# An S5 layer on eight cores: input products dealt out over six turns, chunk input products first, and gate weights loaded in column quarters

## The chip, the cores and the metric

The kernel runs on one Trainium2 chip, on all 8 cores at once, with no exchange between them. Each core holds one prompt of 2048 positions and 16 sample sequences of 4 positions, so 2112 columns of 1024 features. The metric is the device time of the slowest core in microseconds; before the change it is 3047.04 (median of two runs, 3046.33 to 3047.74).

## The reference: one step of a four-layer trunk

Layers 0 and 3 mix with a chunked spatial gating MLP, layer 1 with an RG-LRU, layer 2 with S5, and each is followed by a squared-ReLU MLP of width 4096. Only the S5 mixer is touched. Cut to what matters:

```python
u = h @ w_in                                            # h = rmsnorm(x), (T, 1024)
bu = einsum('blgh,gph->blgp', u_blk, bb)                # complex, 64 groups, 64 states each
bu[:, 0] += ab * x_prev
xs = associative_scan(x[t] = ab * x[t-1] + bu[t])
y = Re(einsum('blgp,ghp->blgh', xs, c)) + d_skip * u
o_a, o_b = split(gelu(y) @ w_glu, 2)                    # w_glu (1024, 2048)
x = x + o_a * sigmoid(o_b)
```

## The kernel before

**Stages.** The program is written engine by engine: `pe_program`, `act_program`, `dve_program`, `pool_program` and `sp_program` each list their instructions in a fixed order, and counting semaphores tie them together. Nothing is scheduled by a planner. A job of TensorE that fills a PSUM bank raises `a_full` or `d_full`; ScalarE (for `a_`) or VectorE (for `d_`) empties the bank and raises `a_free` or `d_free`. Each of the two rings has four banks. `s5_a` tells the count of a named job from the table `S5_JOBS`, so TensorE and ScalarE walk the same list.

**The S5 mixer** (stage `mix2`) splits the 1024 features into 8 chunks `c` of 128 features (8 groups of 16). The time axis is taken in steps of 8 positions (`EL`), 256 steps for the prompt. For a chunk there are four kinds of TensorE work:

- `u_part(c, t)`: the input product, 8 matmuls for the 512 columns of tile t (t = 0 to 3) or the 64 of tile 4, line 796. ScalarE copies the result into `c_uc[c]` (line 1628 or 1631).
- `v_chunk(c)`: what each step of 8 adds to the states, 64 matmuls of 32 rows for the prompt (line 1159) and 32 for the samples (line 1168), with the weights `c_bb`. It takes all four VectorE banks.
- `chunk(c)` on VectorE: rotates these sums by a table (lines 2340 to 2347, six operations), scans them (line 2353, eight) and rotates back into the states `c_sp` (lines 2361 to 2364, four). The last four wait until TensorE has finished the y of the chunk before, which reads the same `c_sp`. The last of them raises `s_sp`.
- `y_chunk(c)`: six groups of output positions, (7,6), (5,4), 3, 2, 1, 0. Each group has an **input side** (line 1184: 15, 11, 4, 3, 2 and 1 matmuls on `c_uc`) and a **state side** (lines 1193 and 1201, 128 and 32 matmuls in all, on `c_sp` and `c_ss`). ScalarE writes gelu of the result over `c_uc[c]` (lines 1650, 1653).

**Order.** TensorE does the inputs of chunks 0 to 2 and v of 0 and 1 first, and then eight turns c = 0 to 7. Turn c holds the five input products of chunk c + 3 (turns 0 to 4), then v of chunk c + 1 (turns 1 to 6), then y of chunk c. In y the six groups follow one another, each with its input side and then its state side. Turn 7 has, ahead of y, the first seven of the eight matmuls of three gate sums (`gate_a`, line 1145). Ahead of the turns, the sums of squares of tiles 3 and 4 (`norm`) stand behind the fourth and the fifth input product.

**Weights.** GpSimd issues the big weight loads (line 521), two transfers of 1 MB a block. Block 23, the first half of `w_glu`, goes into the slot of `w_in` and so waits for the last input product; block 24, the second half, goes over the normed inputs, `c_Wb`. Both are issued in turn 5 of GpSimd's own loop, ahead of its small operations for chunk 5. Block 25, the first of the MLP behind, is issued when the last `s_sp` is there. SyncE issues, per chunk, the tables `c_tab` (1 MB), the weights `c_kc` of y (0.75 MB) and `c_bb` of v (0.5 MB), and when the last state is there the two outputs `sre_p` and `sim_p` (line 744), whose 4096 numbers each go out one by one.

Of the kernel before, what the change touches and what calls it, by code (L numbers as in the profile page):

```python
# [88 lines left out]
U_TILES = {c: [2, 3, 0, 1, 4] if c == 7 else [0, 1, 2, 3, 4] for c in range(8)}  # L89
S5_JOBS = [("u", 0, 0), ("u", 0, 1), ("u", 1, 0), ("u", 1, 1), ("norm", 3), ("u", 0, 2), ("norm", 4), ("u", 1, 2),  # L90
           ("u", 0, 3), ("u", 0, 4), ("v", 0), ("x0", 0), ("x0", 1), ("u", 1, 3), ("u", 1, 4)]
S5_JOBS += [("u", 2, t) for t in U_TILES[2]] + [("v", 1)]
# [41 lines left out]
def build():  # L134
# [72 lines left out]
    s_stage = sem("s_stage")  # L207
    s_sq, s_rs, s_xn = sem("s_sq"), sem("s_rs"), sem("s_xn")
# [320 lines left out]
    def pool_s5():  # L529
# [4 lines left out]
        for c in range(8):  # L534
            if c == 5:
                pool_weights(23, 25)
# [253 lines left out]
    def pe_program():  # L790
# [330 lines left out]
        def s5():  # L1121
# [52 lines left out]
            def y_chunk(c):  # L1174

                pe.wait_ge(s_wt[c % 2], 16 * (c // 2 + 1))
                for js in ((7, 6), (5, 4), (3,), (2,), (1,), (0,)):
                    bk = A.fill()
                    n = NB if len(js) == 2 else NBS
# [7 lines left out]
                    if js[0] == 7:  # L1187
                        pe.wait_ge(s_sp, c + 1)
# [32 lines left out]
            for t in U_TILES[2]:  # L1221
# [3 lines left out]
            for c in range(8):  # L1225
                if c < 5:
                    for t in U_TILES[c + 3]:
                        u_part(c + 3, t)
                if 0 < c < 7:
                    v_chunk(c + 1)  # L1230
                if c == 7:
# [11 lines left out]
            for oc in range(3):  # L1243
                gate_a(Wa_, 0, oc, banks[oc], 7, 8).then_inc(d_full, 1)
            Wb_ = w_ready(wb0 + 2)
            for T in range(5):
                for oc in range(8):
                    if T > 0 or oc > 2:
                        bk = Dr.fill()
                        gate_a(Wa_, T, oc, bk, 0, 8).then_inc(d_full, 1)  # L1250
                        assert Dr.k == s5_gate(8 * T + oc)
                    bk = A.fill()
# [52 lines left out]
    def act_program():  # L1305
# [315 lines left out]
        def s5():  # L1621
# [37 lines left out]
            u_part(1, 0)  # L1659
            u_part(1, 1)  # L1660
# [4 lines left out]
            u_part(0, 2)  # L1665
            norm_rt(M0[st] + 4, 64)
            table(GELU)
            u_part(1, 2)
# [7 lines left out]
            for t in U_TILES[2]:  # L1676
                u_part(2, t)
            v_samples(1)
            for c in range(8):
                if c < 5:  # L1680
                    for t in U_TILES[c + 3]:
                        u_part(c + 3, t)
                if 0 < c < 7:
                    v_samples(c + 1)
                y_chunk(c)
# [803 lines left out]
```

## Time and profile before

| | us |
|---|---|
| median of the runs | 3047.04 |
| the profiled execution | 3044.6 |
| its slowest core (core 4), first to last instruction | 3043.6 |
| the other cores | 3023.8 to 3040.0 |

The profile is of one execution, read on core 4, in microseconds from that core's first instruction. In that core S5 runs from 1542 to 1852, of which the turns are 1576 to 1726. "Granted clock" is TensorE's: 1.00 stands for 2.4 GHz and 0.50 for 1.2 GHz. An idle time that ends with "issue" is one at whose end the profile shows no semaphore.

### The profile page before, as it was taken

Reading aid. Unit: us, or ns where it says so; the run is one execution under the profiler, and the core shown is the slowest. Engines: PE = TensorE matmul, PEld = TensorE weight load, DVE = VectorE, ACT = ScalarE, POOL = GpSimd, SP = SyncE. Lnnn points to the kernel's source line nnn. Section 1 sums busy time; section 2 is a strip of 40 time slices with the busy share of each in tenths; the row PEclk is TensorE's granted clock in tenths of the full one; section 3 lists DMA queues with packets and bytes.
Section 4 is the critical chain, followed back from the end, with each engine's and each line's share of the span. In section 5 each row is a group of like instructions: output and inputs, shape, how many; then the busy total and the mean of one; then the engine's idle time right before and its main releaser. Section 6 shows DMA issues by size and latency. Waiting matters only on the chain.

```text
span 3043.6 us, 48317 instructions; the slowest of 8 cores (3023.8 to 3043.6 us)
## 1 busy us (share of the span) xinstructions
PE 2825.9 (93%) x17527; PEld 1384.1 (45%) x17778; DVE 1475.8 (48%) x2743; ACT 1355.2 (45%) x2262; POOL 134.0 (4%) x207
## 2 busy tenths in 40 slices
PE   6898999999788799999999799999999999999997
PEld 3444444444233344444456444444444444444444
DVE  2644464744789635665578564312214653212225
ACT  4535344333899653344443125343245435333353
POOL 1000000000000000000013100000000000000000
PEclk8999999999899899999999899999999999999998
DMA  9205032242000523232024914113123013113002
GB/s 190 57 1 90 14 75 50 70 79 48 2 1 1 85 33 67 52 73 52 32 101 136 103 11 84 29 28 56 28 49 56 1 25 63 29 28 56 1 1 115
DMA packets 90509, 157.73 MB, mean 52 GB/s; under 512 B 28684, under 2 KB 33060, under 8 KB 88232
## 3 DMA queue, kind: packets, MB, share of 16 engines
q0 software_dynamic: 48576, 92.54, 19.3%
q1 hardware_dynamic: 41704, 62.09, 6.8%
q8 instruction: 149, 2.44, 0.3%
q14 instruction: 80, 0.66, 0.1%
HBM read 218.25 MB, written 28.88 MB: 81 GB/s over the span
## 4 chain that ended last, share of the span: by engine, by line
PE 79%; DVE 8%; issue 6%; ACT 4%; DMA 2%; DVEq 0%; POOL 0%; ACTq 0%; another core or an unknown queue 0%; SPq 0%; POOLq 0%
PE ps L796 72%; PE ps L1145 2%; DMA W<-w_in_a 2%; PE ps L1184 1%; DVE p_tab L1781 1%; PE ps L1193 1%; DVE xn_l_t L1756 1%; PE ps L800 1%; DVE p_tt L1781 1%; DVE xc L2253 1%; DVE p_tab L1787 1%; ACT L1313 1%; DVE x L1768 1%; PE ps L1159 1%; PE ps L954 0%
## 5 line engine op out<-in xcount | busy, mean ns | idle before, releaser
L796 PE MATMUL ps<-hb_l,W 128*128 128x512 bf16 (+1 forms) x5025 | 927.8, 342 | 29.9 <-DVE x L1768 18.6
L796 PE MATMUL ps<-xn_l_t,W 128*128 128x512 bf16 (+1 forms) x5036 | 935.2, 342 | 18.2 <-ACT rl L1376 5.1
L1768 DVE TENSOR_TENSOR x<-ps,x 128x512 f32<-128x512 f32 (+1 forms) x720 | 422.6, 597 | 1009.7 <-PE ps L796 1007.2
L1376 ACT ACTIVATE rl<-ps 128x512 f32<-128x512 f32 (+1 forms) x640 | 331.8, 518 | 917.0 <-PE ps L796 916.0
L796 PEld LDWEIGHTS ps<-hb_l,W 128*128 128x128 bf16 x5120 | 433.3, 98 | 512.9 <-issue 35.2
L796 PEld LDWEIGHTS ps<-xn_l_t,W 128*128 128x128 bf16 x5120 | 436.0, 98 | 502.7 <-issue 24.0
L1381 ACT ACTIVATE hb_l<-rl 128x512 bf16<-128x512 f32 (+1 forms) x640 | 355.7, 556 | 60.0 <-ACT rl L1376 1.5
L796 PE MATMUL ps<-xnT,W 128*128 128x512 bf16 (+1 forms) x1258 | 237.1, 348 | 16.3 <-DVE x L1768 5.3
L1317 ACT ACTIVATE sq<-x 128x4096 bf16<-128x4096 f32 (+5 forms) x51 | 136.6, 2678 | 122.3 <-DVE x L1768 44.0
L796 PEld LDWEIGHTS ps<-xnT,W 128*128 128x128 bf16 x1280 | 111.0, 101 | 140.2 <-issue 23.6
L1756 DVE SCALAR_TENSOR_TENSOR xn_l_t<-x,gains,rs 128x512 bf16<-128x512 f32 (+1 forms) x160 | 92.9, 653 | 144.6 <-ACT rs L1331 144.6
L796 PE MATMUL ps<-W,xnT 128*128 128x512 bf16 (+1 forms) x528 | 121.9, 385 | 10.3 <-DVE xnT L1756 8.6
L796 PE MATMUL ps<-xnTb,W 128*128 128x512 bf16 x502 | 118.2, 393 | 9.5 <-ACT xc L1549 6.2
L521 POOL DMA_DIRECT2D W<-w_ff x64 | 47.8, 755 | 1527.7 <-PE ps L796 1057.3
L1313 ACT ACT_TABLE_LOAD x63 | 80.8, 1283 | 39.0 <-PE ps L796 38.1
L1483 ACT ACTIVATE u<-ps 128x512 f32<-128x512 f32 (+1 forms) x80 | 40.4, 521 | 118.8 <-PE ps L796 118.7
L796 PE MATMUL ps<-sq,onesb 128*128 128x512 bf16 (+1 forms) x353 | 77.4, 365 | 15.4 <-ACT sq L1317 8.9
L796 PEld LDWEIGHTS ps<-xnTb,W 128*128 128x128 bf16 x512 | 51.2, 101 | 75.2 <-issue 21.0
L796 PEld LDWEIGHTS ps<-W,xnT 128*128 128x128 bf16 (+1 forms) x544 | 53.2, 100 | 70.4 <-issue 13.8
L796 PE MATMUL ps<-y,W 128*128 128x512 bf16 (+1 forms) x312 | 70.1, 373 | 9.7 <-DVE y L2261 4.1
L1145 PE MATMUL ps<-c_u,W 128*128 128x512 bf16 (+1 forms) x320 | 64.3, 344 | 10.9 <-issue 7.5
L2085 DVE TENSOR_TENSOR tmp<-ps,bsB 128x1024 f32<-128x1024 f32 x32 | 39.2, 1224 | 59.2 <-PE ps L954 58.1
(254 smaller groups left out, 2150.7 us busy)
## 6 DMA issues: line engine op xcount, KB each, us to landing
W<-w_ff POOLq DMA_DIRECT2D x64, 1024.0 KB, 12.7
xin<-xp SPq DMA_DIRECT2D x16, 512.0 KB, 6.4
W<-w_in_a POOLq DMA_DIRECT2D x8, 1024.0 KB, 13.5
t_scr<-p_tab SPq DMA_DIRECT2D x8, 1024.0 KB, 4.1
c_tab<-t_scr SPq DMA_DIRECT2D x8, 1024.0 KB, 6.8
y_p<-yo SPq DMA_DIRECT2D x16, 512.0 KB, 3.0
c_kc<-w_scr SPq DMA_DIRECT2D x8, 768.0 KB, 4.4
W<-w_out_a POOLq DMA_DIRECT2D x4, 1024.0 KB, 13.6
```

The lines of the kernel that those rows point to most:

```text
L521: pool.dma_start(out=w_tile(k)[:, 4 * hh:4 * hh + 4, :], in_=src[:, 4 * hh:4 * hh + 4, :]).then_inc(s_w[k % 4], 16)
L796: ins = pe.matmul(out, lhsT=l_, rhs=r_, start=(i == 0), stop=(i == n - 1))
L1145: ins = pe.matmul(s5_cols(ps[:, bk, :], T), lhsT=Wa[:, fc, oc * 128:(oc + 1) * 128], rhs=s5_g(T, fc), start=(fc == 0), stop=(fc == 7), ski ...
L1313: act.preload_act_table_set(name)
L1317: ins = act.activation(out=sq[:, first:last, :n], in_=x[:, first:last, t0:t0 + n], func=AF.Square)
L1376: act.activation(out=rl[:, :w], in_=ps[:, bk, :w], func=AF.Relu).then_inc(a_free, 1)
L1381: act.activation(out=f_hb[l][n % 2][:, fc, :w], in_=rl[:, :w], func=AF.Square).then_inc(s_h, 1)
L1483: act.activation(out=(g_u[:, fc, :w] if t < 4 else g_u4[:, fc, :]), in_=ps[:, bk, :w], func=AF.Gelu).then_inc(a_free, 1)
L1756: ins = dve.scalar_tensor_tensor(out[:, c, :], x[:, c, t0:t0 + n], gain[:, c:c + 1], rs[m % 2][:, :n], ALU.mult, ALU.mult)
L1768: dve.tensor_tensor(x[:, oc, t0:t0 + w], ps[:, bk, :w], x[:, oc, t0:t0 + w], ALU.add).then_inc(d_free, 1)
L1781: own(dve.tensor_tensor(out, a, b, ALU.mult))
L2085: ins = dve.tensor_tensor(g_tmp[:, :, :cn], pm, g_bs[:, :, :cn], ALU.add)
```

## The change

1. The input products of chunks 3 to 7, which were dealt chunk by chunk to turns 0 to 4, are dealt tile by tile to turns 0 to 5 (3, 3, 3, 3, 4 and 4 large tiles, the 64-column tile behind the tile 3 of its chunk).
2. In a turn v stands ahead of the input products.
3. In y the input sides of the first four groups are done together, then comes the wait for the states, then the state sides of these four; groups 1 and 0 stay as they were.
4. Block 23 is loaded in four column quarters of 0.5 MB, in GpSimd's turns 1, 2, 4 and 6, each as soon as the columns that it overwrites have had their last use. Block 24 moves from turn 5 to turn 6 of GpSimd, and waits for the input product (7, 1).
5. Turn 7 prepares four gate sums, not three, and the first sum of the second half is begun ahead of the last gelu.
6. Ahead of the turns both sums of squares move forward by two input products.

```diff
+U_REST = [(c, t) for c in range(3, 8) for t in ([2, 0, 1, 3] if c == 7 else [0, 1, 2, 3])]
+U_TURN, _k = [], 0
+for _n in (3, 3, 3, 3, 4, 4, 0, 0):
+    U_TURN.append([])
+    for _c, _t in U_REST[_k:_k + _n]:
+        U_TURN[-1] += [(_c, _t), (_c, 4)] if _t == 3 else [(_c, _t)]
+    _k += _n
...
 for _c in range(8):
-    if _c < 5:
-        S5_JOBS += [("u", _c + 3, t) for t in U_TILES[_c + 3]]
     if _c > 0 and _c < 7:
         S5_JOBS += [("v", _c + 1)]
+    S5_JOBS += [("u", *_j) for _j in U_TURN[_c]]
     S5_JOBS += [("y", _c)]
...
-                s, v = block_read({14: 12, 23: 22, 24: 22, 26: 23}.get(k, k - 4))
+                s, v = block_read({14: 12, 24: 21, 26: 23}.get(k, k - 4))
                 pool.wait_ge(s, v)
+            if k == 24:
+
+                pool.wait_ge(a_full, s5_a("u", 7, 1))
...
+    def pool_glu_quarter(n):
+
+        src = wblocks[23].rearrange("(kc p) f -> p kc f", p=128)
+        cols = slice(256 * n, 256 * n + 256)
+        pool.wait_ge(a_full, s5_a("u", 2 * n + 1, 4))
+        pool.dma_start(out=W[:, 0, :, cols], in_=src[:, :, cols]).then_inc(s_wg if n < 2 else s_w[3], 16)
...
         for c in range(8):
-            if c == 5:
-                pool_weights(23, 25)
+            if c in (1, 2, 4):
+                pool_glu_quarter({1: 0, 2: 1, 4: 2}[c])
+            if c == 6:
+                pool_weights(24, 25)
+                pool_glu_quarter(3)
...
-                for js in ((7, 6), (5, 4), (3,), (2,), (1,), (0,)):
+                js_ = ((7, 6), (5, 4), (3,), (2,), (1,), (0,))
+                bks = []
+
+                def inputs_part(js):
                     bk = A.fill()
+                    bks.append(bk)
...
-                    if js[0] == 7:
-                        pe.wait_ge(s_sp, c + 1)
+
+                def state_part(bk, js):
...
+                for js in js_[:4]:
+                    inputs_part(js)
+                pe.wait_ge(s_sp, c + 1)
+                for n_, js in enumerate(js_):
+                    if n_ >= 4:
+                        inputs_part(js)
+                    state_part(bks[n_], js)
+
             u_part(0, 0)
             u_part(0, 1)
+            norm(M0[st] + 3, 512)
             u_part(1, 0)
             u_part(1, 1)
-            norm(M0[st] + 3, 512)
+            norm(M0[st] + 4, 64)
             u_part(0, 2)
-            norm(M0[st] + 4, 64)
...
                 if c == 7:
 
+                    pe.wait_ge(s_wg, 32)
                     Wa_ = w_ready(wb0 + 1)
-                    banks = [Dr.fill() for m in range(3)]
-                    for oc in range(3):
+                    banks = [Dr.fill() for m in range(4)]
+                    for oc in range(4):
                         gate_a(Wa_, 0, oc, banks[oc], 0, 6)
...
+            Wb_ = w_ready(wb0 + 2)
+            b_bank = A.fill()
+            gate_a(Wb_, 0, 0, b_bank, 0, 7)
             pe.wait_ge(a_free, s5_a("y", 7))
-            for oc in range(3):
+            gate_a(Wa_, 0, 0, banks[0], 7, 8).then_inc(d_full, 1)
+            gate_a(Wb_, 0, 0, b_bank, 7, 8).then_inc(a_full, 1)
+            for oc in range(1, 4):
                 gate_a(Wa_, 0, oc, banks[oc], 7, 8).then_inc(d_full, 1)
```

TensorE, turn 2, before (`c_xn` is the normed input of a tile, `c_u` the inputs of a chunk, `c_bb` the weights of v, `c_kc` those of y, `c_sp` and `c_ss` the states):

```order
L796 MATMUL ps<-c_xn_147,W 128x512 x8
L796 MATMUL ps<-c_xn_148,W 128x512 x8
L796 MATMUL ps<-c_xn_149,W 128x512 x8
L796 MATMUL ps<-c_xn_150,W 128x512 x8
L796 MATMUL ps<-c_xn_151,W 128x64 x8
L1159 MATMUL ps<-c_u_155,c_bb 128x256 x64
L1168 MATMUL ps<-c_u_155,c_bb 128x16 x32
L1184 MATMUL ps<-c_u_154,c_kc_166 128x256 x15
L1193 MATMUL ps<-c_sp,c_kc_166 32x256 x32
L1184 MATMUL ps<-c_u_154,c_kc_166 128x256 x11
L1193 MATMUL ps<-c_sp,c_kc_166 32x256 x32
```

The same turn now:

```order
L1178 MATMUL ps<-c_u_155,c_bb 128x256 x64
L1187 MATMUL ps<-c_u_155,c_bb 128x16 x32
L815 MATMUL ps<-c_xn_149,W 128x512 x8
L815 MATMUL ps<-c_xn_150,W 128x512 x8
L815 MATMUL ps<-c_xn_151,W 128x64 x8
L815 MATMUL ps<-c_xn_147,W 128x512 x8
L1207 MATMUL ps<-c_u_154,c_kc_166 128x256 x26
L1207 MATMUL ps<-c_u_154,c_kc_166 128x272 x7
L1216 MATMUL ps<-c_sp,c_kc_166 32x256 x80
L1224 MATMUL ps<-c_ss,c_kc_166 32x16 x8
```

Four large input products became three, v moved to the front, where it follows on the state side of the turn before, and 33 matmuls of the input side now stand together ahead of the first state product.

GpSimd, between its operations for chunk 5 and chunk 6, now (before, both halves of `w_glu`, as rows of `128x4x1024 x2`, stood one chunk earlier, and nothing stands here):

```order
L570 TENSOR_TENSOR c_Xp<-c_Xp,c_l 128x4
L530 DMA c_Wb<-w_glu 128x4x1024 x2
L538 DMA W<-w_glu 128x8x256
L562 CAST c_ss<-c_X_168 128x64 x2
L564 TENSOR_TENSOR c_Xp<-c_wre,c_tab_171 128x4
```

The second half and the last quarter of the first half are issued here, 2.5 MB where 4 MB were.

## Rows read from the trace of the kernel before

**Rows 1.** The page: busy time and chain by engine, and an instruction queue.
```profile
PE 2825.9 (93%) x17527; PEld 1384.1 (45%) x17778; DVE 1475.8 (48%) x2743; ACT 1355.2 (45%) x2262; POOL 134.0 (4%) x207
PE 79%; DVE 8%; issue 6%; ACT 4%; DMA 2%; DVEq 0%; POOL 0%; ACTq 0%; another core or an unknown queue 0%; SPq 0%; POOLq 0%
q8 instruction: 149, 2.44, 0.3%
```
**Rows 2.** Stretches: us, busy of PE, PEld, DVE, ACT, POOL, clock, DMA share, GB/s.
```profile
1602.40:1621.30 18.90, 18.18 (x331) 12.20 (x332) 15.94 (x19) 6.00 (x22) 5.62 (x8) 1.00 0.37 128
1659.10:1676.00 16.90, 11.80 (x292) 8.65 (x292) 16.13 (x19) 3.50 (x17) 7.00 (x10) 0.99 1.00 210
1676.00:1693.70 17.70, 13.15 (x292) 9.47 (x292) 16.11 (x19) 3.51 (x15) 5.38 (x8) 0.91 1.05 236
1720.20:1740.60 20.40, 9.78 (x62) 3.99 (x62) 0.76 (x2) 1.79 (x4) 0.00 (x0) 0.50 1.16 49
```
**Rows 3.** Timeline, start of S5: start us, us, instruction, idle before it.
```profile
1548.70 1.89 PE L796 MATMUL ps<-sq,onesb 128*128 128x512 bf16 x8
1552.26 6.96 DVE L1756 SCALAR_TENSOR_TENSOR c_xn<-x,gains,rs 128x512 bf16<-128x512 f32 x16 [4.62 <-ACT rs L1331]
1557.90 2.12 PE L796 MATMUL ps<-c_xn,W 128*128 128x512 bf16 x16 [2.79 <-DVE c_xn L1756]
```
**Rows 4.** Timeline, turn 1 and the ends of its neighbours.
```profile
1592.70 7.09 PE L796 MATMUL ps<-c_xn,W 128*128 128x512 bf16 x39 [0.16 <-issue]
1599.72 1.93 PE L1159 MATMUL ps<-c_u,c_bb 32*128 32x256 bf16 x64
1601.91 1.23 DVE L2340 TENSOR_TENSOR c_wre<-ps,c_tab 128x1024 f32<-128x1024 f32 x1 [4.52 <-PE ps L1159]
1602.45 1.80 PE L1184 MATMUL ps<-c_u,c_kc 128*128 128x256 bf16 x15 [0.57 <-ACT c_Vs L1643]
1611.61 7.09 PE L796 MATMUL ps<-c_xn,W 128*128 128x512 bf16 x39 [0.16 <-issue]
1617.37 1.21 DVE L2364 TENSOR_TENSOR c_sp<-c_wim,c_tab 128x1020 bf16<-128x1020 f32 x1
```
**Rows 5.** Timeline, turns 5 and 6: TensorE at its stalls, VectorE at its last operation.
```profile
1669.11 1.81 PE L1159 MATMUL ps<-c_u,c_bb 32*128 32x256 bf16 x57
1674.10 1.21 DVE L2364 TENSOR_TENSOR c_sp<-c_wim,c_tab 128x1020 bf16<-128x1020 f32 x1
1674.71 0.39 PE L1159 MATMUL ps<-c_u,c_bb 32*128 32x256 bf16 x7 [3.80 <-issue]
1691.39 1.59 PE L1159 MATMUL ps<-c_u,c_bb 32*128 32x256 bf16 x51 [3.12 <-issue]
1691.37 1.21 DVE L2364 TENSOR_TENSOR c_sp<-c_wim,c_tab 128x1020 bf16<-128x1020 f32 x1
```
**Rows 6.** DMA issues from 1657 to 1698: size in KB, median us to landing.
```profile
W<-w_glu POOLq DMA_DIRECT2D x2, 1024.0 KB, 19.9
c_Wb<-w_glu POOLq DMA_DIRECT2D x2, 1024.0 KB, 37.7
```
**Rows 7.** Timeline, the last states, their outputs and TensorE behind them.
```profile
1709.11 1.21 DVE L2364 TENSOR_TENSOR c_sp<-c_wim,c_tab 128x1020 bf16<-128x1020 f32 x1
1710.69 0.39 SPq L744 DMA_DIRECT2D sre_p<-c_Xp  x1
1725.84 0.40 ACT L1653 ACTIVATE c_u<-ps 128x272 bf16<-128x272 f32 x1 [1.06 <-PE ps L1201]
1734.91 0.61 PE L1145 MATMUL ps<-c_u,W 128*128 128x512 bf16 x1 [7.52 <-issue]
```
**Rows 8.** DMA from 1711 to 1766: packets of a queue, MB, share; issues as above.
```profile
q1 hardware_dynamic: 8224, 0.03, 33.5%
W<-w_ff POOLq DMA_DIRECT2D x2, 1024.0 KB, 39.9
sim_p<-c_Xp SPq DMA_DIRECT2D x1, 16.0 KB, 55.6
```

More of the change, by code:

```diff
@@ L86, in chunk_at @@
     return None
-U_TILES = {c: [2, 3, 0, 1, 4] if c == 7 else [0, 1, 2, 3, 4] for c in range(8)}
-S5_JOBS = [("u", 0, 0), ("u", 0, 1), ("u", 1, 0), ("u", 1, 1), ("norm", 3), ("u", 0, 2), ("norm", 4), ("u", 1, 2),
+U_REST = [(c, t) for c in range(3, 8) for t in ([2, 0, 1, 3] if c == 7 else [0, 1, 2, 3])]
[5 more added lines that the diff above has]
+    _k += _n
+S5_JOBS = [("u", 0, 0), ("u", 0, 1), ("norm", 3), ("u", 1, 0), ("u", 1, 1), ("norm", 4), ("u", 0, 2), ("u", 1, 2),
            ("u", 0, 3), ("u", 0, 4), ("v", 0), ("x0", 0), ("x0", 1), ("u", 1, 3), ("u", 1, 4)]
-S5_JOBS += [("u", 2, t) for t in U_TILES[2]] + [("v", 1)]
+S5_JOBS += [("u", 2, t) for t in range(5)] + [("v", 1)]
 for _c in range(8):
-    if _c < 5:
-        S5_JOBS += [("u", _c + 3, t) for t in U_TILES[_c + 3]]
     if _c > 0 and _c < 7:
         S5_JOBS += [("v", _c + 1)]
+    S5_JOBS += [("u", *_j) for _j in U_TURN[_c]]
     S5_JOBS += [("y", _c)]
@@ L207, in build @@
     s_stage = sem("s_stage")
+    s_wg = sem("s_wg")
     s_sq, s_rs, s_xn = sem("s_sq"), sem("s_rs"), sem("s_xn")
@@ L1220, in s5 @@
             u_part(1, 4)
-            for t in U_TILES[2]:
+            for t in range(5):
                 u_part(2, t)
@@ L1225, in s5 @@
             for c in range(8):
-                if c < 5:
-                    for t in U_TILES[c + 3]:
-                        u_part(c + 3, t)
                 if 0 < c < 7:
                     v_chunk(c + 1)
+                for cu, t in U_TURN[c]:
+                    u_part(cu, t)
                 if c == 7:
+                    pe.wait_ge(s_wg, 32)
                     Wa_ = w_ready(wb0 + 1)
-                    banks = [Dr.fill() for m in range(3)]
-                    for oc in range(3):
+                    banks = [Dr.fill() for m in range(4)]
+                    for oc in range(4):
                         gate_a(Wa_, 0, oc, banks[oc], 0, 6)
                     pe.wait_ge(a_free, s5_a("y", 6))
-                    for oc in range(3):
+                    for oc in range(4):
                         gate_a(Wa_, 0, oc, banks[oc], 6, 7)
@@ L1241, in s5 @@
                 assert A.k == s5_a("y", c)
+            Wb_ = w_ready(wb0 + 2)
+            b_bank = A.fill()
+            gate_a(Wb_, 0, 0, b_bank, 0, 7)
             pe.wait_ge(a_free, s5_a("y", 7))
-            for oc in range(3):
+            gate_a(Wa_, 0, 0, banks[0], 7, 8).then_inc(d_full, 1)
+            gate_a(Wb_, 0, 0, b_bank, 7, 8).then_inc(a_full, 1)
+            for oc in range(1, 4):
                 gate_a(Wa_, 0, oc, banks[oc], 7, 8).then_inc(d_full, 1)
-            Wb_ = w_ready(wb0 + 2)
             for T in range(5):
                 for oc in range(8):
-                    if T > 0 or oc > 2:
+                    if T > 0 or oc > 3:
                         bk = Dr.fill()
@@ L1251, in s5 @@
                         assert Dr.k == s5_gate(8 * T + oc)
+                    if T == 0 and oc == 0:
+                        continue
                     bk = A.fill()
@@ L1658, in s5 @@
             u_part(0, 1)
-            u_part(1, 0)
-            u_part(1, 1)
             norm_rt(M0[st] + 3, 512)
@@ L1664, in s5 @@
             norm_sq(*TILES[4])
-            u_part(0, 2)
+            u_part(1, 0)
+            u_part(1, 1)
             norm_rt(M0[st] + 4, 64)
             table(GELU)
+            u_part(0, 2)
             u_part(1, 2)
@@ L1675, in s5 @@
             u_part(1, 4)
-            for t in U_TILES[2]:
+            for t in range(5):
                 u_part(2, t)
@@ L1679, in s5 @@
             for c in range(8):
-                if c < 5:
-                    for t in U_TILES[c + 3]:
-                        u_part(c + 3, t)
                 if 0 < c < 7:
                     v_samples(c + 1)
+                for cu, t in U_TURN[c]:
+                    u_part(cu, t)
                 y_chunk(c)
```

## The prediction

> **What bounds the kernel now.** I read the page first. TensorE is busy for 93% of the span and holds 79% of the chain of waits; 6% of the chain is "issue" [rows 1]. So the kernel is bound by TensorE, and the change adds no matmul and removes none. It can only win back TensorE's idle time in the S5 stage, so next I read that stage in stretches, one per turn. In turn 1 TensorE is busy for 18.18 of 18.90 us [rows 2], and turns 2 to 4 have the same length. Turn 5 lasts 16.90 us with 11.80 busy, turn 6 17.70 with 13.15. There is the idle time, because these turns have no input products.
>
> The timeline tells who sets a turn's length. In turn 1 TensorE goes 7.0 us on input products (1592.70 to 1599.72), 2.7 on v with the short wait behind it (to 1602.45) and 9.2 on y (to 1611.61) [rows 4]. VectorE takes the chunk up at 1601.91 and ends its last operation at 1617.37 + 1.21 = 1618.58, so 16.7 us [rows 4]. Between chunks it needs GpSimd's hand-over: its chunk 6 cannot begin before 1675.31 and its states are there at 1692.58, 17.3 us later [rows 5]. Call the moment when the last states (chunk 7) are there **S**: 1709.11 + 1.21 = 1710.3 [rows 7]. VectorE's chain is 17 us a chunk and TensorE's turn 18.9 while there are input products, 11.2 to 11.8 afterwards. In turns 0 to 4 TensorE is the slower by about 1.9 us, in turns 5 and 6 VectorE is, by about 5.5.
>
> A third actor is the instruction stream. TensorE stands 3.80 us within the 64 matmuls of one v and 3.12 us within those of the next, with no semaphore at the end [rows 5]. Between these two stops lie 7 + 32 matmuls of v, all 196 of y, and 13 of the next v: about 248 matmuls, two equal pieces of 124. TensorE's queue brings 2.44 MB in 149 packets, 16.4 KB each, for 17527 matmuls and as many weight loads, 118 pairs a packet [rows 1]. I take it that each such stop is a wait for a packet. From 1674.71 to 1691.39 two pieces go by, 8.3 us each, while the gate weights (4 MB, landed after 19.9 and 37.7 us) load [rows 6], with the DMA engines full [rows 2]. By the Trainium skill ("Runtime: NRT & Kernel Launch", Instruction fetch mechanics), instructions come in blocks of 256, and the crossing from one to the next is mostly hidden. This trace agrees with the first and not with the second.
>
> Behind S comes the worst of it. SyncE issues the two state outputs at 1710.69: 8224 packets for 0.03 MB, the second landing after 55.6 us, and the 2 MB of MLP weights beside them take 39.9 [rows 7, 8]. The last gelu of y starts at 1725.84, 15.5 us behind S where 9.2 would do, then TensorE does two matmuls and stands 7.52 us until 1734.91 [rows 7]. That is S + 24.6. From 1720.2 to 1740.6 the granted clock is 0.50, 1.2 GHz, after that stretch of trickling matmuls [rows 2].
>
> **The change, part by part.**
>
> *Sums of squares two products earlier.* The first now starts after two products and not after four; a large product takes 7.09 / 33 x 8 = 1.72 us (32 large matmuls and 7 of an eighth the width [rows 4]). VectorE's normalising starts 3.4 us earlier than 1552.26, and the product that stood 2.79 us at 1557.90 [rows 3] finds its input ready. All that follows moves by 3.4 us: the 2.8, and 0.6 of a wait ahead of the second sum. VectorE is free for it, so this is all gain, handed on to the first v.
>
> *Dealing over six turns.* Turns 0 to 3 lose one large product: 18.9 - 1.7 = 17.2 us. Turns 4 and 5 have four: 18.9. Turn 6 has none, as before. Turn 1 opened at 1592.7 [rows 4]; now at 1592.7 - 3.4 - 1.7 = 1587.6. Turns 2 to 5 then open at 1604.8, 1622.0, 1639.2 and 1658.1, and turn 6 at 1677.0. Before, turn 6 opened 13 matmuls ahead of 1691.39 - 3.12 = 1688.3 [rows 5].
>
> *VectorE's chain against that.* A chunk's 16.7 us are 12.0 up to the end of its scans and 4.7 for the four operations that rotate back, and these wait for the y of the chunk before. So chunk 5 is ready at 1658.1 + 4.7 = 1662.8. Chunk 6 is taken up 0.4 later and scanned by 1675.2, but rotated back only when turn 5 is through: 1677.0 + 4.7 = 1681.7. Chunk 7 is scanned by 1682.1 + 12.0 = 1694.1, and S = **1698.8** if turn 6 ends by 1694.1. Turn 6 has 11.8 us of work, and so 5.3 of room.
>
> *v first.* It now follows the state side at once. That takes the wait for v off VectorE (it stood 4.52 us at 1601.91 [rows 4]), but puts 160 small matmuls and 96 more end to end, two pieces of the instruction stream in about 7.8 us where the input products used to lie between. While only SyncE's loads run I take 0 for it, and bound it by 0 and by the 8.3 - 3.9 = 4.4 us that a dense piece loses under the gate weights [rows 5].
>
> *Gate weights in quarters.* Before, all 4 MB loaded in turns 5 and 6. Now 0.5 MB each load in turns 0 to 3, and 2.5 MB from about 1666, when the product (7, 1) is done, to 1666 + 37.7 x 2.5 / 4 = 1690. The last quarter is needed when turn 7 opens, at 1690 or later: 0 to 3 us, I take 0. Three pieces of the stream fall in that load, each 4.4 us late: up to 13 us, of which 5 have cover in turn 6 and some in turn 5. I add 3 us to S: **S = 1702**. Quarters move rows of a quarter the length; if a transfer cost the same per row they would take as long as a whole block, about 19 us each, and still land before turn 7.
>
> *Input sides together.* Costs nothing where TensorE does not wait for states (turns 0 to 5). In turn 7 it lets 33 x 0.12 = 3.9 us go ahead of the wait and not 1.8.
>
> *One more gate sum*: 7 x 0.216 = 1.5 us moved ahead of y. Turn 7 opens at about 1695, so 28 gate matmuls (6.0) and the input sides (3.9) bring TensorE to the states at 1705, 3 us behind S. Before, it was there at S. What GpSimd and SyncE issue stays tied to S, so the storm of small packets opens at the same distance from S, and y's state side lies 3 us deeper in it. I take the end of the stop at S + 24.6 + 1.5 = 1728, between 24.6 and 27.6. Behind it 612 gate matmuls are left where 617 were: 1 us.
>
> *Sum.* 1734.9 - 1728 = 7, and 1 for the gate matmuls: 8 us. On the profiled execution's 3044.6 that is 3036.6; the median shown is 2.4 us above it, so the forecast is **3039 us**.
>
> **The rivals.**
>
> *The packets come in time.* By the rule named above, the crossings cost nothing. As a mechanism here: in the new order TensorE crosses into a new piece within the first state products of turn 7, and if its packet is asked for before the small packets clog the engines, the 7.52 us stop and most of the trickle go too, y ends at about 1708 and the clock stays up. That saves some 12 us more: **3027**. For it: other turns run through with light loads. Against: two long stops and the one behind S stand in the trace. Chance 0.15.
>
> *Nearly nothing.* The gain up to S is given back. The storm ends by its own clock and not by TensorE's: SyncE's outputs need 55.6 us, and if y's state side, now deeper in it, ends later, or the stops of the 2.5 MB load all fall on turns 5 and 6, 2 us are left: **3045**. Chance 0.20.
>
> *Slower.* The dense stretch of states and v outruns the instruction stream in every turn. It decides from the point where a packet takes over about 5.2 us against the 3.9 that the piece lasts: 1.3 us in six turns eats the 8. At the 8.3 seen under load it is 4.4 us in six turns, less the 8: 18 worse. Half of that is likelier, since SyncE's loads last only 4 to 7 us of a turn: **3056**. For it: turns 5 and 6, where y and v already stand end to end. Against: the stops there go with full DMA engines (1.00 against 0.37 [rows 2]). Chance 0.13.
>
> **How the numbers follow.** Forecast 0.52, the rivals 0.15, 0.20 and 0.13. The forecast's own spread is 3033 to 3043. The range reaches to 3029 below, which leaves out most of the first rival, and to 3048 above, which takes in "nearly nothing" and leaves out most of the last. A measurement of this kernel tells 2%, 61 us, from no change; no case comes near that. Faster by over 2%: 0.01; within: 0.98; slower: 0.01.
>
> **What would show it.** The first v 3.4 us earlier in the stage. Turns 0 to 3 of 17.2 us, 4 and 5 of 18.9; if they are longer, with "issue" stops within v or the state products, the last rival holds. The last states 160 us behind the start of S5, not 168. Stops of 3 to 4 us between 1666 and 1692 only. A stop behind the last y that ends 24 to 28 us after the last states; none would be the first rival. No wait of turn 7's gate matmuls for their weights. The prediction is wrong if the small packets do not delay TensorE in the same measure, or if a quarter's load stops it.

## The result and the profile after

The changed kernel takes **3037.76 us** (median of 14 runs), the kernel before 3047.24 on the same chip. The ratio is 0.9966, with a 95% interval of 0.9955 to 0.9976: 10.4 us less of 3047, clear of the noise and far below the 2% that would count as a change. The profiled execution takes 3038.75 us against 3044.6, 5.85 less; its slowest core is core 0, where core 4 was the slowest before. The stage starts at 1542.2 us on the one and at 1542.0 on the other, so their times can be laid side by side.

First the page of the changed kernel, its busy and chain lines, which answer to [rows 1]:

```profile
PE 2843.8 (94%) x17778; PEld 1388.8 (46%) x17778; DVE 1475.8 (49%) x2743; ACT 1353.3 (45%) x2262; POOL 135.4 (4%) x209
PE 80%; DVE 9%; issue 5%; ACT 4%; DMA 2%; DVEq 0%; POOL 0%; ACTq 0%; SPq 0%; POOLq 0%
```

Then the stage in stretches (start:end, us, busy of PE, PEld, DVE, ACT, POOL, granted clock, DMA share, GB/s). The first six are turns 1 to 6; then come turn 7 up to its state products, y of chunk 7, a stop, and the first gates. They answer to [rows 2]:

```profile
1586.90:1604.69 17.79, 16.04 (x329) 11.72 (x332) 17.02 (x20) 5.32 (x18) 6.60 (x9) 1.00 0.68 164
1604.69:1621.70 17.01, 15.99 (x328) 11.79 (x332) 16.24 (x19) 5.42 (x18) 5.55 (x8) 1.00 0.45 143
1621.70:1638.13 16.43, 15.86 (x328) 11.72 (x332) 15.37 (x17) 5.31 (x18) 6.55 (x9) 1.00 0.71 179
1638.13:1657.06 18.93, 18.00 (x336) 12.55 (x340) 18.16 (x22) 5.91 (x19) 5.98 (x8) 1.00 0.37 127
1657.06:1675.22 18.16, 17.58 (x337) 12.52 (x340) 17.02 (x20) 5.91 (x19) 7.90 (x11) 1.00 0.79 189
1675.22:1692.60 17.38, 13.59 (x293) 10.59 (x293) 16.06 (x18) 3.52 (x14) 5.38 (x8) 0.80 0.77 140
1692.60:1702.40 9.80, 9.79 (x65) 5.88 (x65) 4.93 (x5) 0.40 (x1) 6.67 (x10) 1.00 0.11 1
1702.40:1714.42 12.02, 7.89 (x158) 4.85 (x158) 0.00 (x0) 1.99 (x4) 0.00 (x0) 0.71 1.49 4
1714.42:1729.13 14.71, 0.00 (x0) 0.00 (x0) 0.00 (x0) 0.40 (x1) 0.00 (x0) 0.50 0.89 63
1729.13:1740.00 10.87, 10.86 (x44) 4.39 (x44) 4.30 (x6) 2.19 (x4) 0.00 (x0) 0.74 1.26 88
```

A turn with three large input products takes 16.4 to 17.8 us, one with four 18.2 to 18.9. The ninth stretch is the news: 14.71 us in which TensorE does nothing. The timeline of core 0 around the last states shows what is there, as [rows 7] did (start us, us, instruction, idle before it):

```profile
1696.59 1.21 DVE L2400 TENSOR_TENSOR c_sp<-c_wim,c_tab 128x1020 bf16<-128x1020 f32 x1
1698.17 0.39 SPq L763 DMA_DIRECT2D sre_p<-c_Xp  x1
1698.75 1.54 POOL L530 DMA_DIRECT2D W<-w_ff  x2 [0.74 <-POOL c_Xp L570]
1702.39 2.77 PE L1216 MATMUL ps<-c_sp,c_kc 128*32 128x256 bf16 x78
1706.27 0.29 PE L1216 MATMUL ps<-c_sp,c_kc 128*32 128x256 bf16 x2 [1.11 <-issue]
1729.13 0.23 PE L1224 MATMUL ps<-c_ss,c_kc 128*32 128x16 bf16 x6 [14.71 <-issue]
```

The last states are there at 1696.59 + 1.21 = 1697.8: this is S, 155.6 us into the stage, where core 4 needed 168.3 before. TensorE starts the state products 4.6 us later, does most of them, and stands 14.71 us with six matmuls of chunk 7's y to go, until S + 31.3. Before, the stop stood two gate products behind y and ended at S + 24.6 [rows 7]. So 12.7 us are won up to S, and 6.7 of them are lost again behind it. From the end of the stop to the end of the stage both profiled cores need the same, 117.4 and 117.5 us; 6.0 us are left.

The first row of this fence is the packets that the hardware queue moved from 1699 to 1757, the others the issues of that stretch (KB each, median us to landing), as [rows 8]:

```profile
q1 hardware_dynamic: 8224, 0.03, 41.4%
W<-w_ff POOLq DMA_DIRECT2D x2, 1024.0 KB, 43.7
sim_p<-c_Xp SPq DMA_DIRECT2D x1, 16.0 KB, 61.9
```

**All eight cores, and all kernels of the experiments.** Core 0 could be an accident, so I read five spans on every core of one profiled execution of each kernel and took the mean: the first u product (that is, input product) to the first v; the same to S; S to the end of chunk 7's y; from there to the first product of the next layer (the gates); and the stage, which is the last three together. For kernel after kernel:

```
                                      v0     S    y end  gates  stage   time, ratio to before (95%)
before                               19.3  168.8  +12.6  124.7  306.0
changed                              15.6  156.2  +27.8  115.6  299.6   3037.8  0.9966 (0.9955-0.9976)
e1  changed, 4-byte stores late      15.6  156.3   +9.8  114.0  280.1   3014.8  0.9889 (0.9864-0.9914)
e2  changed, stores in rows          15.6  156.4  +10.2  114.1  280.8   3018.5  0.9896 (0.9869-0.9923)
e3  changed, W_ff late               15.6  155.8  +27.0  115.7  298.6   3032.7  0.9928 (0.9881-0.9975)
e4  before, stores in rows           19.5  168.9   +7.9  115.5  292.3   3028.8  0.9936 (0.9911-0.9961)
e10 changed, stores one group later  15.6  156.5  +11.0  115.3  282.8           0.9907 (0.9875-0.9940)
e2 with one thing altered:
e5  input tiles in five turns        15.6  159.8   +9.4  113.5  282.8           0.9897 (0.9827-0.9966)
e6  v behind the input products      15.6  158.9  +10.4  114.1  283.3           0.9877 (0.9841-0.9912)
e7  y's inputs not ahead             15.6  160.0  +10.3  113.3  283.6           0.9931 (0.9896-0.9967)
e8  norm sums at their old places    19.0  159.2  +10.5  114.3  284.0           0.9927 (0.9893-0.9960)
e9  gate blocks whole                15.6  154.5  +12.0  113.7  280.3           0.9920 (0.9886-0.9953)
e12 three gate sums ahead            15.6  156.4   +5.8  115.9  278.1           0.9903 (0.9865-0.9941)
e11 W_ff late                        15.6  156.9   +8.2  113.3  278.3           0.9920 (0.9888-0.9952)
```

Once the 4-byte stores are out of the way, the stage differs between the cores of a kernel by 1.1 to 2.5 us (standard deviation; 3.6 in e12), so a mean of eight has a standard error of 0.4 to 0.9 us (1.3 in e12), and a difference of two one of about 1. All of it is one execution of each kernel. The times are medians of all runs (for e4 of the three that the ratio is made of). The stages of these means differ by 6.4 us between the kernel before and the changed one, where the ratio means 10.4; the 4 between were not traced. One half of the chip is slower in some executions (which the ratio leaves out; in e4's profiled one this lies outside the stage, and the other half alone gives 292.3 too), and from e5 on and in e10 it reached the stage some 20 us late in many, of the kernel before too, so there the ratio is blurred, the total is left out, and the stage is the measure.

### The profile page after: what moved, and what is told of

It is laid out like the page before. It is cut to its first block, busy times and chain, and to the rows that moved or that the text cites. A ratio compares the mean times of both kernels' runs of the same rounds, so it can differ in the third digit from the quotient of the medians.

```text
span 3037.7 us, 48575 instructions; the slowest of 8 cores (3012.9 to 3037.7 us)
## 1 busy us (share of the span) xinstructions
PE 2843.8 (94%) x17778; PEld 1388.8 (46%) x17778; DVE 1475.8 (49%) x2743; ACT 1353.3 (45%) x2262; POOL 135.4 (4%) x209
## 4 chain that ended last, share of the span: by engine, by line
PE 80%; DVE 9%; issue 5%; ACT 4%; DMA 2%; DVEq 0%; POOL 0%; ACTq 0%; SPq 0%; POOLq 0%
PE ps L815 73%; PE ps L1164 2%; DMA W<-w_in_a 2%; DVE p_tab L1817 1%; PE ps L1207 1%; PE ps L1216 1%; DVE xn_l_t L1792 1%; PE ps L819 1%; DVE p_tt L1817 1%; DVE p_tab L1823 1%; DVE xc L2289 1%; PE ps L1178 1%; ACT L1350 0%; PE ps L973 0%; DVE x L1804 0%
## 5 line engine op out<-in xcount | busy, mean ns | idle before, releaser
L1520 ACT ACTIVATE u<-ps 128x512 f32<-128x512 f32 (+1 forms) x80 | 40.5, 520 | 119.4 <-PE ps L815 119.2
## 6 DMA issues: line engine op xcount, KB each, us to landing
W<-w_ff POOLq DMA_DIRECT2D x64, 1024.0 KB, 15.4
W<-w_in_a POOLq DMA_DIRECT2D x8, 1024.0 KB, 15.4
W<-w_out_a POOLq DMA_DIRECT2D x4, 1024.0 KB, 14.8
```

Of the source, the lines that this page charges most:

```text
L1520: act.activation(out=(g_u[:, fc, :w] if t < 4 else g_u4[:, fc, :]), in_=ps[:, bk, :w], func=AF.Gelu).then_inc(a_free, 1)
```

## Experiments: what holds TensorE behind the last states

Three causes were open: the two outputs of the prompt's last states, written in elements of 4 bytes; the 2 MB of W_ff that load beside them; and the denser stream of the new order by itself.

**e1, the 4-byte stores held until gate product 3.**

```
         sp.wait_ge(s_xp, 8)
+        sp.wait_ge(a_full, s5_a("gate", 3))
```

> The changed kernel, with the two stores of the prompt's last states (4-byte elements, 2 x 16 KB) held until gate product 3 is done; nothing else moves. Times are of the changed kernel's profile: end of the last states (S) 155 to 158 us after the first u product on every core, TensorE's stop behind S over at S+15 to S+35 us.
> Theory A, the 4-byte stores hold up the packet with TensorE's next instructions: the stop is over by S+15 to S+17 on every core (the one core that shows it now, core 5, has S+15.0), the stage from the first u product to the first product of the next layer is 286 to 291 us on every core instead of 286 to 306, and the total is 15 to 18 us shorter: 3020 to 3024.
> Theory B, the 2 MB load of W_ff that starts at the same time does it: stop and total as in the changed kernel, 3035 to 3040.
> Theory C, the denser stream of TensorE does it by itself: the same as B.

Measured: 3014.76 us, 23 less than the changed kernel; stages of 275.3 to 282.9 us; y ends at S + 6.7 to S + 11.4. Theory A, and more than it asked (it had 286 to 291 us of stage and 15 to 18 of gain): core 5, which I had taken as free of the stores, was held too. The timeline of core 0, from the last states on:

```profile
1691.34 1.21 DVE L2401 TENSOR_TENSOR c_sp<-c_wim,c_tab 128x1020 bf16<-128x1020 f32 x1
1694.50 2.37 PE L1217 MATMUL ps<-c_sp,c_kc 128*32 128x256 bf16 x80
1700.97 0.21 PE L1225 MATMUL ps<-c_ss,c_kc 128*32 128x16 bf16 x6 [1.89 <-issue]
1701.21 1.67 PE L1165 MATMUL ps<-c_u,c_Wb 128*128 128x512 bf16 x7
1709.23 0.39 SPq L764 DMA_DIRECT2D sre_p<-c_Xp  x1
```

The stop stands at the same six matmuls as in the changed kernel, but has 1.89 us instead of 14.71. The stores go out at 1709.23 and still take 25.3 and 42.8 us to land; beside long gate products that costs next to nothing (the gates take 114.0 us in the mean, in e2 114.1).

**e2, the stores in place, in rows of 128 bytes.**

```
-                sp.dma_start(out=O[nm].rearrange("(k q) -> q k", q=128), in_=c_Xp[:, ri]).then_inc(s_sod, 16)
+                sp.dma_start(out=O[nm].rearrange("(q k) -> q k", q=128), in_=c_Xp[:, ri]).then_inc(s_sod, 16)
```

> The changed kernel, with the last states of the prompt stored where they are now, but in rows of 128 bytes (2 x 128 packets instead of 2 x 4096; the array's order is turned back outside).
> Theory A (4-byte stores): stop behind S over by S+15 to S+17 on every core, total 3020 to 3024, as with the late stores or up to 2 us better, since nothing of the stores is left.
> Theory B (load of W_ff) and theory C (denser stream): 3035 to 3040, the stop still to S+20 to S+35 on most cores.

Measured: 3018.51 us, stages of 278.7 to 283.1 us, y ending at S + 8.9 to S + 11.0. Theory A again: it is the form of the stores, not their number of bytes or their place. The packets and issues of core 0 from 1693.5 to 1740:

```profile
q0 software_dynamic: 1056, 2.10, 26.5%
q1 hardware_dynamic: 205, 0.02, 0.3%
W<-w_ff POOLq DMA_DIRECT2D x2, 1024.0 KB, 11.4
```

W_ff, which took 43.7 us beside the 4-byte packets, now takes 11.4. The Trainium skill ("DMA: Bandwidth & Descriptors", Why small descriptors are slow) names a fixed cost per packet on the internal bus and 32 bytes of metadata for each; the 8192 packets of 4 bytes that keep the engines busy for some 50 us here agree with its direction.

**e3, the load of W_ff held until gate product 3, the 4-byte stores in place.**

```
                 pool.wait_ge(s_sp, 8)
+                pool.wait_ge(a_full, s5_a("gate", 3))
```

> The changed kernel, with the load of the next layer's first weight block (W_ff, 2 MB) held until gate product 3 is done; the 4-byte stores stay where they are.
> Theory A (4-byte stores): the stop stays within 3 us of where it is, S+20 to S+35, total 3035 to 3040. If the stores alone fill the engines less than with the load, some cores may come free at S+20.
> Theory B (load of W_ff): stop over by S+15 to S+17, total 3020 to 3024.
> Theory C (denser stream): 3035 to 3040.

Measured: 3032.68 us; y ends at S + 20.2 to S + 31.6 (mean 27.0 against 27.8), stage 1.0 us shorter. Theory A; B falls, and C by e1 and e2. The stores alone do it, and the load adds little to it. On core 0:

```profile
1698.10 3.32 PE L1217 MATMUL ps<-c_sp,c_kc 128*32 128x256 bf16 x72
1721.09 0.23 PE L1225 MATMUL ps<-c_ss,c_kc 128*32 128x16 bf16 x6 [9.74 <-issue]
```

and its packets from 1694.5 to 1710:

```profile
q1 hardware_dynamic: 4231, 0.02, 102.5%
q8 instruction: 1, 0.02, 2.9%
```

The 4-byte packets alone fill all 16 engines (102.5%). The one instruction packet among them starts at S + 14.8 and takes 7.2 us by its record (5.8 to 7.8 on the eight cores), where the same packet takes 0.9 or 1.0 in e2.

**e4, the kernel before, stores in rows.** The edit is that of e2.

> The kernel before the change, with the last states of the prompt stored in rows of 128 bytes.
> Theory A: before the change the stop behind S ended at S+25 to S+27 on three cores and at S+15 to S+20 on five. Without the stores it ends at S+10 to S+15 on all; the slowest cores (0, 1, 4) lose 10 to 12 us, the total 8 to 12 us: 3035 to 3039. The difference to the changed kernel with the same stores is then the whole gain up to S, 12 to 16 us.
> Theories B and C: 3044 to 3048.

Measured: ratio 0.9936; the runs that the ratio is made of take 3027.45 to 3028.91 us, and the ratio means 19.5 us less (against the 3047.24 of the result it is 18.4), where I expected 8 to 12. The stage is 292.3 us, 13.7 shorter. The stores cost the kernel before 13.7 us and the changed kernel 299.6 - 280.8 = 18.8. Without them the change is worth 292.3 - 280.8 = **11.5 us** of stage; with them, 306.0 - 299.6 = 6.4. The 5.1 between is what the change lost to the stores. The totals say the same: the three fastest executions take 3014.4 to 3018.5 us in e2 and 3027.5 to 3028.9 in e4, some 12 us apart.

**e10, the stores held for one group of y only.**

```
         sp.wait_ge(s_xp, 8)
+        sp.wait_ge(a_full, s5_a("y", 7) - 5)
```

> The changed kernel with its 4-byte stores, held only until the first group of y of chunk 7 is done, some 3 us behind the place where TensorE begins the piece of its instructions that lies across y of chunk 7 (S+3 to S+5 us), so that the packet asked for there is not behind them.
> Theory A1, one packet is what the stores cost: it now comes in 1 to 5 us, the next one is asked for ahead of 256 gate instructions (54 us of work) and its lateness hides: y ends at S+9 to S+12 on all cores, the stage has 280 to 283 us (changed kernel: mean 299.6), total 3014 to 3020.
> Theory A2, the stores slow all that is fetched while they last, whenever they start: y ends at S+18 or later, or the gates (115.6 us in the changed kernel) take 8 us more; total 3025 to 3038.

Measured: stage 282.8 us; y ends at S + 9.2 to S + 13.7, the gates take 115.3 us in the mean, 119.2 on core 7. Theory A1: all 4-byte packets are still there, from S + 7 to S + 75, and 16.8 of the 18.8 us are back. What the stores cost is nearly all in the one packet of instructions that TensorE asks for inside y. The expectation had the packet after it hidden by 54 us of gate products; a piece of them lasts 25.4. That hides its lateness on six cores; on core 4 it costs 1 us, and on core 7 it starts 26.7 us after it was due, and TensorE stands 3.42 us:

```profile
1761.02 0.59 PE L816 MATMUL ps<-c_u,c_Wb 128*128 128x512 bf16 x2 [3.42 <-issue]
```

The 2 us that are missing against e2 lie on cores 1, 3, 4 and 7, where the packet, late behind W_ff already, met the beginning of the stores and came 5.4 to 7.5 us after it was due (3.3 to 3.9 on the others).

**How the packets are asked for.** Counting the instruction stream in pieces of 256, each has one packet. From turn 1 to the first gates, on every core of all fourteen kernels, each stop of TensorE of 1 us or more with no semaphore at its end stands within two instructions of the border of two pieces, but for one kind: beside the 4-byte stores, in the kernel before, the changed one and e3, y has short stops inside a piece too (core 0 of the changed kernel: 1.11, 1.04 and 1.20 us; core 4 before: 2.36). What holds those no run shows. In the changed kernel they cost nothing of their own, since on every core TensorE then still waits 5 us or more for the packet behind them.

The piece that holds most of y's state side begins 2 to 6 us behind S; in the kernels with four gate sums its successor begins with y's last matmuls, in the kernel before with the third gate product. I laid the beginning of the piece beside the start of the next record of the instruction queue, on every core, and take the first for the moment when the second is due. Without stores and load (e11) the packet starts 0.4 to 0.9 us after the piece begins; with the load of W_ff (e2) 2.8 to 4.0; with stores alone (e3) 4.4 to 16.6; with both (changed kernel) 3.5 on core 5 and 15.4 to 28.7 on the others. Starts alone mislead here: with stores alone the next piece begins 10.2 to 12.8 us after its packet's start, in the changed kernel 2.3 to 2.7 (9.3 on core 5), so that y ends at nearly the same time in both, S + 27.0 and S + 27.8. By the Trainium skill ("Runtime: NRT & Kernel Launch", Instruction fetch mechanics) the next page is fetched while the current one runs, and crossing costs little. e11 agrees with it, the changed kernel doesn't: its packets come late when others fill the 16 DMA engines (102.5% in e3).

## Experiments: what each part of the change is worth

All of these stand on e2, so that the stores do not blur them.

**e5, five turns.**

```
-for _n in (3, 3, 3, 3, 4, 4, 0, 0):
+for _n in (4, 4, 4, 4, 4, 0, 0, 0):
```

> Base of this run and the next three: the changed kernel with the last states stored in rows of 128 bytes (label e2_state_rows), where the last states end (S) 155.5 to 158.6 us after the first u product, y of chunk 7 ends at S+8.9 to S+11, the stage has 278.7 to 283.1 us (mean 280.8) and the total is 3014 to 3018. Here the u tiles are dealt over turns 0 to 4, four sums and the small one each, as before the change; all else as in the base.
> Theory A, the dealing carries the gain: a TensorE-bound turn is 18.9 us instead of 17.2, two more at the end are bound by VectorE's chain; S comes 5 to 6 us later (161 to 163), the stage has 286 to 287, the total 3020 to 3023.
> Theory B, v ahead carries it and the dealing is worth little: S at 157 to 158, the stage within 1.5 us of the base, total 3014 to 3019.

Measured: S 3.4 us later, stage 2.0 us longer. Between A and B: the turns are 18.2 to 18.4 us (three starts of v on core 4: 1602.06, 1620.48, 1638.64), not 18.9; 0.7 us of it is what e7 gives for y's input side.

**e6, v behind the input products.**

```
-                if 0 < c < 7:
-                    v_chunk(c + 1)
                 for cu, t in U_TURN[c]:
                     u_part(cu, t)
+                if 0 < c < 7:
+                    v_chunk(c + 1)
```

The job list and ScalarE's order follow.

> The base, with v of the next chunk behind the u products of its turn, as before the change; the dealing over six turns stays.
> Theory A (dealing): TensorE bounds the turns, and the order inside one moves its work little; S up to 3 us later, stage 281 to 284, total 3015 to 3021.
> Theory B (v ahead): VectorE's chain of about 16 us per chunk now starts 5 to 7 us later in each turn; 1.5 us in each of six turns, S 9 us later (165), stage 289 to 290, total 3023 to 3027.

Measured: S 2.5 us later, stage 2.5 us longer: A, at its upper end. Most of the loss sits in turn 4, where four large products stand ahead of v. VectorE waits there, 1.6 to 4.6 us on the eight cores (core 4):

```profile
1638.37 7.31 PE L815 MATMUL ps<-c_xn,W 128*128 128x512 bf16 x40
1645.61 1.93 PE L1178 MATMUL ps<-c_u,c_bb 32*128 32x256 bf16 x64
1647.80 1.23 DVE L2376 TENSOR_TENSOR c_wre<-ps,c_tab 128x1024 f32<-128x1024 f32 x1 [2.22 <-PE ps L1178]
```

**e7, y's input products a group at a time.**

```
-                for js in js_[:4]:
-                    inputs_part(js)
-                pe.wait_ge(s_sp, c + 1)
                 for n_, js in enumerate(js_):
-                    if n_ >= 4:
-                        inputs_part(js)
+                    inputs_part(js)
+                    if n_ == 0:
+                        pe.wait_ge(s_sp, c + 1)
                     state_part(bks[n_], js)
```

> The base, with y's input products in their old place, a group ahead of each group of state products (only the first ahead of the wait for the states).
> Theory A (TensorE comes to the states of chunk 7 some 4 us after S, so what is ahead of the wait doesn't matter): stage and total within 1 us of the base.
> Theory B (VectorE's chain bounds turns 4 to 7 too): 2.1 us of input products fall behind the states in each such turn: 4 to 8 us longer, 3019 to 3025.

Measured: stage 2.8 us longer, S 3.6 later. Neither size: A said within 1, B 4 to 8. A turn grows from 16.4 to 17.1 us, even where TensorE waits for no states; that is 0.6 to 0.7 us in each turn, less where a packet is late anyway. The old order switches six times more between input and state products; if the loss lies in the switches, one costs about 0.1 us by this estimate. No run shows that, or why.

**e8, the norm sums at their old places.** The two sums go back behind u (1, 1) and u (0, 2), on TensorE and on ScalarE.

> The base, with the two norm sums of the start of the stage in their old places.
> Theory A: the start costs 3.4 us again (v of chunk 0 at 18.9 us instead of 15.6 from the first u product), nothing makes it up behind it: S 3 to 3.5 us later, stage 283.8 to 284.3, total 3017 to 3021.
> Theory B: the later turns, bound by TensorE's sum of work, take up the wait: S within 1 us of the base.

Measured: the first v at 19.0 us instead of 15.6, S 2.8 us later, stage 3.2 us longer: theory A. The old wait is back (core 4, whose stage starts at 1542.59):

```profile
1558.78 2.12 PE L815 MATMUL ps<-c_xn,W 128*128 128x512 bf16 x16 [2.94 <-DVE c_xn L1792]
1561.72 1.93 PE L1178 MATMUL ps<-c_u,c_bb 32*128 32x256 bf16 x64 [0.83 <-ACT c_u L1668]
```

**e9, the gate blocks whole.**

```
-            if c in (1, 2, 4):
-                pool_glu_quarter({1: 0, 2: 1, 4: 2}[c])
             if c == 6:
-                pool_weights(24, 25)
-                pool_glu_quarter(3)
+                pool_weights(23, 25)
```

The wait for the first two quarters goes with them, and block 23 waits for its slot as before the change.

> Base of this run and the next two: the changed kernel with the last states stored in rows of 128 bytes (label e2_state_rows; S at 156.4 us, y end at S+10.2, stage 280.8, means of eight cores). Here both gate weight blocks are loaded whole, 4 MB from the opening of turn 6 on, as before the change; no quarters.
> Theory A (the quarters are needed for the first sums): the load starts at S-22, the first block lands 20 us later, TensorE's gate sums of turn 7 wait 1 to 3 us, and instruction pieces come late under the load: stage 3 to 5 us longer, total 3017 to 3023.
> Theory B (the quarters give nothing, since the wait ends ahead of the states anyway): stage within 1 us of the base.

Measured: stage 280.3 against 280.8, no difference. Theory B in size, by another way than it said. Without quarters in turns 1, 2 and 4 hardly an instruction packet is late there, and S comes 1.9 us earlier, at 154.5. The 4 MB then cost it behind: a stop of 4.15 us ends turn 6's y, and the 28 gate products take 7.75 us instead of 6.20, at a mean granted clock of 0.80 (core 0):

```profile
1682.46 0.19 PE L1221 MATMUL ps<-c_ss,c_kc 128*32 128x16 bf16 x4 [4.15 <-issue]
1683.48 7.75 PE L1161 MATMUL ps<-c_u,W 128*128 128x512 bf16 x28
```

**e12, three gate sums ahead.**

```
-                    banks = [Dr.fill() for m in range(4)]
-                    for oc in range(4):
+                    banks = [Dr.fill() for m in range(3)]
+                    for oc in range(3):
```

The other lines that name the fourth sum follow.

> The base with three gate sums ahead of y of chunk 7 instead of four (21 products instead of 28 ahead of the states).
> Theory A (TensorE is behind the states of chunk 7 and never waits for them): 7 products of 0.22 us move behind y: y ends at S+8.5, the rest takes 1.5 us more, the stage stays within 0.5 us.
> Theory B (more sums ahead are worth their time): the stage is 1.5 us longer.

Measured: stage 278.1 us, 2.7 *shorter* (seven cores have 275.6 to 280.0, core 2 has 286.3). Neither theory. The difference is about twice its standard error, 1.4 us, and comes from one execution of each, so that the fourth sum costs time is likely, not sure. With three, TensorE is at the state products when the states come and runs through y to the gates (core 0, last states at 1689.5):

```profile
1689.67 2.37 PE L1216 MATMUL ps<-c_sp,c_kc 128*32 128x256 bf16 x80 [0.30 <-DVE c_sp L2400]
1694.22 1.68 PE L1164 MATMUL ps<-c_u,c_Wb 128*128 128x512 bf16 x7
```

With four, core 0 of e2 has its last states at 1692.2, and then:

```profile
1695.15 2.37 PE L1216 MATMUL ps<-c_sp,c_kc 128*32 128x256 bf16 x80
1701.72 0.22 PE L1224 MATMUL ps<-c_ss,c_kc 128*32 128x16 bf16 x6 [1.99 <-issue]
1701.96 3.15 PE L1164 MATMUL ps<-c_u,c_Wb 128*128 128x512 bf16 x7
```

It is 3 us behind its states, so its piece of instructions begins at S + 3.6 and the packet comes behind W_ff's transfers, 3.6 us later; then 1.99 us of stop, and seven gate products at 3.15 us instead of 1.68, at a granted clock of 0.50 instead of 1.00. With three sums the piece begins at S + 1.1, and its packet starts 0.3 us later. On the two cores of e12 where it began at S + 3.3 and S + 3.6 (7 and 2), the packet started 4.2 and 4.8 us after it was due, and y ended at S + 7.1 and S + 7.3 instead of S + 4.8 to S + 6.2. In e12 the next border lies behind y, at the second gate product, so their stop stands there (core 2):

```profile
1709.10 2.74 PE L1164 MATMUL ps<-c_u,c_Wb 128*128 128x512 bf16 x6 [3.06 <-issue]
```

So three sums do not keep every core in time; these two are also the slowest of e12, 280.0 and 286.3 us.

**e11, stores in rows and W_ff late.** The edits of e2 and e3 together.

> The base, with the load of W_ff held until gate product 3 is done, the version meant as the best of all.
> Theory A (the load by itself costs a little: with the 4-byte stores in place holding it back gave 3 to 5 us): y of chunk 7 ends 0 to 1 us earlier, stage 279.5 to 281, total 3013 to 3017.
> Rival: held back, the load meets the sample states' path or the next layer's first products: stage up to 3 us longer, 3018 to 3020.

Measured: stage 278.3 us, 2.5 us shorter, a little better than theory A; the gates take 113.3, and no stop is left in y on any core. TensorE begins the piece inside y as late as in e2 there (S + 2.8 to S + 5.5), so with the packet in time the fourth sum's lateness costs no stop. Its fastest execution took 3008.8 us. Rows, W_ff late and three sums together were not tried.

## Why the prediction was right, and where it was not

The total was forecast at 3039 and is 3037.8; the profiled execution at 3036.6 and is 3038.75. The path is the forecast one: time is won up to S, and the stop behind it stays. But two steps were off by some 5 us each, in opposite directions, so that the total came so close is partly luck.

- *Start of the stage, 3.4 us.* Right: the first v comes at 15.6 us instead of 19.3 (mean), and taking it back costs 3.2 us (e8).
- *Turns of 17.2 and 18.9 us, opening at 1604.8, 1622.0, 1639.2, 1658.1 and 1677.0.* Nearly: they open at 1604.7, 1621.7, 1638.1, 1657.1 and 1675.2. What was missed is that y's input side ahead of the states shortens a turn by 0.7 us (e7), a step I priced at nothing.
- *VectorE's chain.* Not drawn far enough. With the shorter turns it is now the bound: S moves by 17.1 us per chunk in most turns, with 0.4 us idle between two chunks, and by 17.4 or more where v comes later (in e9 17.1 almost throughout).
- *S = 1702, of which 3 us for late pieces.* Mis-sized. S is 1697.8 on core 0, and 156.2 us into the stage in the mean, where the sum without the 3 us gave 156.8. A stop of 3.17 us was there, within turn 6's v as forecast, and hid beside VectorE's work on chunk 6 but for 0.7 us (VectorE then stands 1.1 us where 0.4 is usual):

```profile
1675.15 0.60 PE L1178 MATMUL ps<-c_u,c_bb 32*128 32x256 bf16 x13
1678.86 1.21 DVE L2400 TENSOR_TENSOR c_sp<-c_wim,c_tab 128x1020 bf16<-128x1020 f32 x1
1678.93 1.86 PE L1178 MATMUL ps<-c_u,c_bb 32*128 32x256 bf16 x51 [3.17 <-issue]
```

- *v first, 0.* As a cost right: no stop above 1.2 us in turns 1 to 5 of core 0, and none above 2.0 on the other cores. The rival "slower" fell on this. As a gain missed: it is worth 2.5 us (e6).
- *Quarters, no wait.* Right, and they bring nothing (e9).
- *One more gate sum, 1 us won.* Not won: on the profiled cores the part behind the stop is as long as before, 117.5 us against 117.4. Without the stores the sum seems to cost 2.7 us (e12), since it brings TensorE to the states late. I had it 3 us late and counted that as harmless.
- *The stop ends at S + 24.6 to S + 27.6.* Mis-sized: S + 31.3 on core 0, and on five of eight cores beyond S + 30; before, three of eight ended beyond S + 24, the others by S + 20.5. I had added only the 1.5 us by which TensorE is deeper in the stores. The delay of the one packet does not grow like that. In the mean the piece begins at the same distance from S in both kernels (3.1 us before, 3.3 after), and its packet starts 9.4 us later before the change and 20.9 after; from the beginning of the piece to that of the next it is 17.6 and 24.2 us. Before, three cores had the packet within 2 us, after it one core, within 4. The pieces begin at S + 2.7 to S + 4.1 before and at S + 2.0 to S + 5.3 after, and the one with the earliest packet before began last, at S + 4.1; what decides between early and late the runs do not show, and it stays open.
- *The rival "packets come in time", 3027.* Its mechanism was the right place to look: with the stores out of the way, y ends at S + 10 and the total is 3014.8 to 3018.5. It does not happen by the new order, as the rival had it, but by moving or reshaping the stores.

Two errors met: 4.2 us more won up to S on the profiled cores, 5.2 more lost behind it. With the 1 us of the gate sum that was not won, this is the difference between 3036.6 and 3038.75.

## What to carry to other kernels

Where an engine runs hundreds of short instructions, as TensorE does in y here, its instruction packets queue with all other packets: keep stores in 4-byte elements away from such stretches, or give them rows, and start big loads once the long instructions have begun. A gain ahead of a disturbance that is tied to the same event is partly given back; take the disturbance away first (here 19 us of stage for one line) and measure the reordering without it. Work moved ahead of a wait is free only as far as the engine still comes to the wait in time.

## What the runs showed of the hardware

- Two stores of 16 KB in 4-byte packets take 25 to 62 us to land (e1, changed kernel), in 128-byte rows 1.4 and 1.5 us (e4, e9); 2 MB of weights take 43.7 us beside the first and 10.5 to 11.4 beside the second.
- An instruction packet starts 0.4 to 0.9 us after it is due with idle DMA engines (e11), 3 to 4 us under a 2 MB load (e2), up to 16.6 us under 4-byte packets (e3) and up to 28.7 under both (changed kernel). A packet that starts among the 4-byte ones then takes 5.8 to 7.8 us (e3), not 0.9 or 1.0 (e2).
- TensorE's packet for a piece of 256 instructions starts when it is in the piece before: at every border of pieces, no packet further ahead than the next has started (core 0 of the changed kernel and of e11).
- The granted clock was 0.50 in the 14.71 us stop and 0.74 in the first 10.87 us of gates behind it; after a stop of 1.99 us seven gate products took 3.15 us (e2), after one of 1.89 us the same seven took 1.67 (e1).
